# Weight casts by DMA issued one per up block instead of in batches between stages: a two-layer hybrid decoder trunk on eight cores

## The chip, the cores and the metric

One Trainium2 chip, all 8 cores, one launch. Each core computes one prompt sequence and 16 of the 128 sample sequences with a full copy of the weights; the cores exchange nothing. The metric is the device time in microseconds of the slowest core.

## What is computed

An inference step of a trunk with two layers, once for a prompt group (8 sequences of 2048 tokens, width 1024) and once for a sample group (128 sequences of 8 tokens, with states and caches). In outline, with float32 inputs:

```python
for layer in (0, 1):
    h = rmsnorm(x, pre_mix)
    if layer == 0:   # "even": gated linear attention next to a conv module (31 taps)
        y = concat(gla(h), conv_module(h)) @ w_out_even
    else:            # "odd": dilated window attention next to spatial gating
        y = concat(dilated_attn(h), u * mix(v)) @ w_out_odd
    x = x + rmsnorm(y, post_mix)
    up = rmsnorm(x, pre_ffn) @ w_up            # 1024 -> 2 * 2816
    g, val = split(causal_conv3(up))
    x = x + rmsnorm((gelu(g) * val) @ w_down, post_ffn)   # "ffn"
```

Outputs are the new activations, the recurrent and convolution states and the K/V caches (copied, shifted by 8 rows, for the sample group).

## The kernel before

**Stages.** Each core treats its prompt as four groups of 512 tokens, P0 to P3, and its sample tokens as one group of 128, S. A stage is one group through one sub-layer: even (layer 0), ffn 0, odd (layer 1), ffn 1. `STAGES` (line 66) orders them by hand: P0 and P1 go through all four sub-layers side by side (even P0, even P1, ffn0 P0, ffn0 P1, odd P0, odd P1, ffn1 P0, ffn1 P1), then P2, P3 and S in the same way. Every engine runs this list with its own instruction stream; semaphores tie them together.

**Weights.** The matmuls take bf16 weights in blocks of 8 x 128 rows by 512 columns (1 MB; some are 0.5 or 0.75 MB). `FIRST_USE` numbers the 51 blocks by first use: 0 to 7 are the even layer's, 8 to 24 the first ConvFFN's (up blocks G0_m and V0_m, W0, down blocks D0_..), 25 to 33 the odd layer's (O6, O0, O1, O2, O4, O3, O5, OO0, OO1), 34 to 50 the second ConvFFN's (G1_0 to W1, then six D1_..). Blocks 0 to 7 are cast on POOL. All others are cast by DMA: `pool_cast` (line 445) issues, from POOL's queue, one DMA per block that reads float32 from the input and writes bf16 to a scratch `wsc` in HBM (W0 and W1 take two). From there SP loads each block for each stage into one of four slots (`sp_load_w`, line 511, DMA at line 525), up to four blocks ahead, once the cast has landed and the slot's earlier block has been used.

**When casts are issued.** `CAST_UPTO` (line 442) gives for some stages the number of the block up to which POOL has issued casts at that stage's end. Up to block 17 they go out while POOL still casts the first weights itself (`pool_program`, line 2703). Then: blocks 18 to 27 at the end of POOL's work for even P0, 28 to 33 at the end of even P1, 34 to 41 at the end of ffn0 P0, 42 to 50 at the end of ffn0 P1.

**The ConvFFN stage.** It has 11 up blocks; each has two channel pairs j, each pair two projections of 8 matmuls (`pe_proj`, line 1208). ACT copies the raw result (line 1997) and writes the last tap (line 2000), DVE adds two taps per half (lines 2039, 2042) and multiplies (line 2048). POOL (`pool_ffn`, line 1832) copies two halo columns in before each pair (line 1846) and out after it (line 1855). ACT and DVE wait for these copies. Up blocks G and V serve two blocks b each, so a pair of loads is let go every second block. Then come six down blocks (line 1889). From P2 on, and in layer 1, POOL also issues one copy of a sample cache piece (line 471) behind each up block; the two first ConvFFN stages issue none.

**Tables.** In even P1, SP's queue also holds the making of the attention bias tables: `sp_odd_params` and `sp_tables` (lines 591 and 615) wait for small writes to HBM (LU, LD) and issue some 17 loads of short rows (512 bytes and 32 bytes) for them. They stand ahead of the next weight loads in SP's queue. POOL's part (`pool_tables`) comes ahead of its casts at the end of even P1, and waits for LD.

**The odd stage** writes each new K/V tile through one of two staging buffers `od_P_kvs` (DVE copy at line 2645, store from ACT's queue at line 2469); a buffer is overwritten once its store has landed.

Of the kernel before, what the change touches and what calls it, by code (L numbers as in the profile page):

```python
# [51 lines left out]
def first_row(name):  # L52

    return 128 * DOWN_K[int(name[-1])][0] if name[0] == "D" else 0
# [26 lines left out]
FIRST_USE = list(dict.fromkeys(n for _, n in WPLAN))  # L81
# [51 lines left out]
class Signal:  # L133
# [5 lines left out]
    def up(self, key, by=1):  # L139

        assert key not in self.marks, key
        self.value += by
        self.marks[key] = self.value
        return self.sem, by
# [294 lines left out]

CAST_UPTO = {("P", 0, "even", 0): 28, ("P", 1, "even", 0): 34, ("P", 0, "ffn", 0): 42, ("P", 1, "ffn", 0): len(FIRST_USE)}


def pool_cast(N, pool, upto):

    while N.cast_next < upto:
        j = N.cast_next
        N.cast_next += 1
        tn, l, kc, parts = N.blocks[FIRST_USE[j]]  # L450
        bi = N.bidx[FIRST_USE[j]]
        ncols = sum(p[2] for p in parts)
        sig = N.cast[j]
        for n, (d0, s0, n_) in enumerate(parts):
            r0 = first_row(FIRST_USE[j])
            src = N.dram[tn][l, r0:r0 + 128 * kc, s0:s0 + n_].rearrange("(k p) c -> p k c", p=128)
            dst = N.wsc[bi, :, 0:kc * ncols].rearrange("p (k c) -> p k c", k=kc)[:, :, d0:d0 + n_]
            pool.e.dma_start(out=dst, in_=src).then_inc(*sig.up((j, n), 16))
# [7 lines left out]
def pool_copy(N, pool, n):  # L466

    upto = min(N.copy_next + n, len(COPY_PIECES))
    while N.copy_next < upto:
        nm, cn, W, i, r0, n = COPY_PIECES[N.copy_next]  # L470
        pool.e.dma_start(out=N.dram[nm][i, r0:r0 + n, :], in_=N.dram[cn][i, 8 + r0:8 + r0 + n, :]).then_inc(*N["st_copy"].up(N.copy_next, 16))  # L471
        N.copy_next += 1
# [192 lines left out]
def pool_tables(N, pool):  # L665
    B, up = N.par, N["pool_par"].up
    pool.wait_ge(N["st_lu"], "d")
    pool.e.memset(B.tp[11][:], 0.0).then_inc(*up(("tp", 11)))
    pool.wait_ge(N["ld_late"], "all")
    pool.e.tensor_copy(out=tok(B.wx[0:8, 0:1, 0:1], 0, [[128, 4], [8, 16], [1, 8]]), in_=tok(B.wst[0:8, 0:1, 0:1], 0, [[128, 4], [0, 16], [1, 8]]))  # L670
    pool.e.tensor_copy(out=tok(B.revx[0:8, 0:1], 0, [[8, 16], [1, 8]]), in_=tok(B.Jrev[0:8, 120:121], 0, [[0, 16], [1, 8]])).then_inc(*up("revx"))
# [164 lines left out]
def load_x(N, eng, kind, g, tiles):  # L836
    for t in tiles:
        buf, sig = x_staging(N, kind, g, t)
        if (kind, g) != ("P", 0) and t >= 2:
            eng.wait_ge(N["pe_io"], ("x", kind, g, t - 2, 4))  # L840
        elif (kind, g) != ("P", 0):
            for who, mark in last_of_tile(kind, g, t % 2):
                eng.wait_ge(N[who], mark)
        eng.e.dma_start(out=buf[:], in_=dram_tile(N, "x", kind, g, t)).then_inc(*sig.up((kind, g, t), 16))
# [93 lines left out]
def pool_yout(N, pool, kind, g, tiles):  # L938
    for t in tiles:
        buf = N.tile1 if t % 2 else N.tile0  # L940
        pool.wait_ge(N["act_io"], ("y", kind, g, t, 4))
        pool.e.dma_start(out=dram_tile(N, "y", kind, g, t), in_=buf[:]).then_inc(*N["st_y%d" % (t % 2)].up((kind, g, t), 16))
# [6 lines left out]
def stage_before(place):  # L949
    i = STAGES.index(place)  # L950
    return STAGES[i - 1] if i else None


def stage_after(place):
    i = STAGES.index(place)
    return STAGES[i + 1] if i + 1 < len(STAGES) else None
# [9 lines left out]
def out_tiles(place, b):  # L966

    if place not in Y_OUT:
        return []
    return range(4) if b is None else [b - 2] if 2 <= b < 6 else []  # L970


def in_tiles(place, b, first):

    nxt = stage_after(place) if place else STAGES[0]
    if nxt is None or nxt[2] != "even":
        return []
    return range(x_tiles(nxt[0])) if b is None else [b - first] if first <= b < first + x_tiles(nxt[0]) else []
# [40 lines left out]
def pool_io(N, pool, place, b):  # L1019

    if out_tiles(place, b):
        pool_yout(N, pool, *Y_OUT[place], out_tiles(place, b))
    if in_tiles(place, b, 5):
        load_x(N, pool, *stage_after(place)[0:2], in_tiles(place, b, 5))
# [152 lines left out]
def wait_stage(N, eng, place):  # L1177

    prev = stage_before(place)
    if prev is not None:  # L1180
        eng.wait_ge(N["act_norm"], ("sq", "post") + prev + (7,))


def wait_kept(N, eng, place):

    if place[2] == "ffn":
        eng.wait_ge(N["pool_ffn"], ("halo", place[0], place[1], place[3], 21))
        if place[0] == "S":
            eng.wait_ge(N["st_sffn"], place[3])
    elif place[2] == "odd":  # L1190
        for n in range(2):
            eng.wait_ge(N["st_kv%d" % n], last_staged(place[0], place[1], n))
        if place[0] == "S":
            eng.wait_ge(N["st_vn"], 0)
# [114 lines left out]
def pool_even(N, pool, kind, g):  # L1309
# [26 lines left out]
    if (kind, g) == GROUPS[1]:  # L1336
        pool_tables(N, pool)
    pool_cast(N, pool, CAST_UPTO.get(place, 0))
    if place[1] == 1 or kind == "S":
# [463 lines left out]
def ff_names(kind, g, l):  # L1803
    return (kind, g, "ffn", l), (512 if kind == "P" else 128)
# [27 lines left out]
def pool_ffn(N, pool, kind, g, l):  # L1832
    place, T = ff_names(kind, g, l)
    B, own, up = N.ff[kind], N["pool_ffn"], N["pool_ffn"].up
    for b in range(11):
        for j in (2 * b, 2 * b + 1):
            u = B.up[j % 2]
            if j >= 2:
                pool.wait_ge(N["dve_ffn"], ("c2", kind, g, l, j - 2, 1))
                pool.wait_ge(own, ("halo", kind, g, l, j - 2))  # L1840
            else:
                wait_stage(N, pool, place)
                wait_kept(N, pool, stage_before(place))
            if kind == "P":
                pool.wait_ge(own, ("halo", kind, g - 1, l, j) if g else ("hal", -1, l))
                pool.e.tensor_copy(out=u[:, :, 0:2], in_=N.hal[l][:, j, :, :]).then_inc(*up(("in", kind, g, l, j)))  # L1846
            else:
                for gv in range(2):
                    pool.wait_ge(N["dve_ffn"], ("hs", l, 22 * gv + 16 * (j // 16)))
                    ins = pool.e.tensor_copy(out=u[:, gv, :, 0:2], in_=B.hs[:, gv * 22 + j, :].rearrange("p (i r) -> p i r", r=2))  # L1850
                ins.then_inc(*up(("in", kind, g, l, j)))
            pool.wait_ge(N["act_ffn"], ("raw", kind, g, l, j, 1))
            if kind == "P":
                pool.wait_ge(own, ("in", kind, g, l, j))
                pool.e.tensor_copy(out=N.hal[l][:, j, :, :], in_=u[:, :, T:T + 2]).then_inc(*up(("halo", kind, g, l, j)))  # L1855
            else:
                for gv in range(2):
                    ins = pool.e.tensor_copy(out=B.ho[:, gv * 22 + j, :, :], in_=u[:, gv, :, 8:10])
                ins.then_inc(*up(("halo", kind, g, l, j)))
        pool_io(N, pool, place, b)  # L1860
        if kind == "P" and (l or g >= 2):
            pool_copy(N, pool, 1)
    pool_cast(N, pool, CAST_UPTO.get(place, 0))
    if kind == "P" and (l or g >= 2):
        for half in range(2):
            for kb in range(2):
                pool.wait_ge(N["pe_ffn"], ("down", half, kb) + place)
                pool_copy(N, pool, 1)
# [344 lines left out]
def pool_odd(N, pool, kind, g):  # L2213
# [12 lines left out]
    else:  # L2226
        pool.wait_ge(N["pe_odd"], ("pv", "P", 3, len(att_pairs("P", 3)) - 1))
        pool.e.tensor_copy(out=B.identb[:], in_=N.ident[:]).then_inc(*up("identb"))
        for b in range(16):
            for part, t0, nt in CACHE_PARTS:  # L2230
# [6 lines left out]
                pool.e.tensor_copy(out=B.vc[b % 2][:, t0:t0 + nt, :], in_=B.cst[:, t0:t0 + nt, 256:512]).then_inc(*up(("vc" + part, b)))  # L2237
    pool_cast(N, pool, CAST_UPTO.get(place, 0))

# [463 lines left out]
def pool_program(N, pool):  # L2703
    load_x(N, pool, "P", 0, range(4))
    pool_params(N, pool)
    pool_first_weights(N, pool, range(4))
    pool_cast(N, pool, NDIRECT + 2)
    pool_first_weights(N, pool, [4, 5])
    pool_cast(N, pool, NDIRECT + 6)
    pool_first_weights(N, pool, [6])  # L2710
    pool_cast(N, pool, NDIRECT + 10)
    pool_first_weights(N, pool, [7])
    for kind, g, what, l in STAGES:
        if what == "even":
            pool_even(N, pool, kind, g)
        elif what == "odd":
            pool_odd(N, pool, kind, g)
        else:
            pool_ffn(N, pool, kind, g, l)
    pool_copy(N, pool, len(COPY_PIECES))  # L2720
    pool_yout(N, pool, "S", 0, range(1))
# [142 lines left out]
```

## Time and profile before

| | us |
|---|---|
| median of 3 runs | 2622.37 (2611.6 to 2815.65) |
| profiled execution, device time | 2613.4 |
| its span, slowest core (core 4) | 2611.8 |
| spans of the eight cores | 2571.2 to 2611.8 |
| mean granted clock of TensorE | 0.860 to 0.867 |

PE is busy in 2060.7 us of the span (79%), DVE in 1622.3, ACT in 1353.4, POOL in 534.6. Of the chain that ended last, 46% is PE, 17% DVE, 15% DMA and 10% issue. The profile is of the slowest core. A DMA share is the mean busy share of the core's 16 DMA engines; q0 is the queue that POOL issues to, q1 the one of SP. A time "to landing" runs from the issue of a DMA to its last completion.

### The profile page before, as it was taken

Reading aid. Unit: us, or ns where it says so; the run is one execution under the profiler, and the core shown is the slowest. Engines: PE = TensorE matmul, PEld = TensorE weight load, DVE = VectorE, ACT = ScalarE, POOL = GpSimd, SP = SyncE. Lnnn points to the kernel's source line nnn. Section 1 sums busy time; section 2 is a strip of 40 time slices with the busy share of each in tenths; the row PEclk is TensorE's granted clock in tenths of the full one; section 3 lists DMA queues with packets and bytes.
Section 4 is the critical chain, followed back from the end, with each engine's and each line's share of the span. In section 5 each row is a group of like instructions: output and inputs, shape, how many; then the busy total and the mean of one; then the engine's idle time right before and its main releaser. Section 6 shows DMA issues by size and latency. Waiting matters only on the chain.

```text
span 2611.8 us, 42014 instructions; the slowest of 8 cores (2571.2 to 2611.8 us)
## 1 busy us (share of the span) xinstructions
PE 2060.7 (79%) x12969; PEld 1092.5 (42%) x12969; DVE 1622.3 (62%) x2813; ACT 1353.4 (52%) x2709; POOL 534.6 (20%) x933
## 2 busy tenths in 40 slices
PE   5848758999797998985864359997979566799985
PEld 2323223444454444442322224445656356644454
DVE  3855956493456958377575779585555343395944
ACT  2354546575345857445444157575544332385843
POOL 3410101131001313011010103132010156431422
PEclk9968878999898999997986569998988855599987
DMA  8999984899957656576291636676564499666876
GB/s 239 210 129 166 139 103 155 184 195 179 181 132 186 222 184 225 170 178 144 97 168 53 192 122 216 205 216 216 200 155 142 129 313 322 230 218 207 239 207 214
DMA packets 136709, 482.15 MB, mean 185 GB/s; under 512 B 16051, under 2 KB 70621, under 8 KB 103059
## 3 DMA queue, kind: packets, MB, share of 16 engines
q1 hardware_dynamic: 77723, 322.12, 39.9%
q0 software_dynamic: 55744, 151.83, 30.2%
q10 hardware_dynamic: 3024, 5.51, 0.6%
q8 instruction: 111, 1.82, 0.3%
q14 instruction: 107, 0.88, 0.1%
HBM read 493.93 MB, written 156.33 MB: 249 GB/s over the span
## 4 chain that ended last, share of the span: by engine, by line
PE 46%; DVE 17%; DMA 15%; issue 10%; ACT 5%; SPq 4%; POOL 1%; DVEq 0%; ACTq 0%; POOLq 0%
PE ps L1208 19%; PE ps L1889 11%; DVE ffn_P_c0t L2039 4%; DMA od_S_cst<-c 3%; DMA wslot<-wsc 3%; PE ps L1243 3%; DMA tile<-xp 2%; PE ps L1497 2%; DVE ffn_P_act L2048 2%; DVE yT_P L1163 2%; DMA y_p<-tile 1%; DVE hT L1127 1%; PE ps L1072 1%; DMA p_kv<-od_P_kvs 1%; PE ps L2252 1%
## 5 line engine op out<-in xcount | busy, mean ns | idle before, releaser
L1208 PE MATMUL ps<-hT,wslot 128*128 128x512 bf16 (+1 forms) x4760 | 912.7, 353 | 101.2 <-DMA wslot<-wsc 43.9
L1208 PEld LDWEIGHTS ps<-hT,wslot 128*128 128x128 bf16 x4760 | 435.1, 100 | 565.7 <-issue 130.5
L1889 PE MATMUL ps<-ffn_P_act,wslot 128*128 128x512 bf16 x1408 | 318.5, 383 | 0.2
L2000 ACT ACTIVATE ffn_P_c0t<-ps,ffnp 128x512 f32<-128x512 f32 x352 | 277.2, 788 | 78.8 <-DVE ffn_P_act L2048 78.7
L2042 DVE SCALAR_TENSOR_TENSOR ffn_P_c0t<-ffn_P_up,ffnp,ffn_P_c0t 128x512 f32<-128x512 f32 x352 | 264.4, 751 | 37.3 <-DVE ffn_P_c0t L2039 0.9
L2039 DVE SCALAR_TENSOR_TENSOR ffn_P_c0t<-ffn_P_up,ffnp,ffn_P_c0t 128x512 f32<-128x512 f32 x352 | 262.1, 745 | 32.8 <-ACT ffn_P_c0t L2000 31.6
L1163 DVE TENSOR_TENSOR yT_P<-yT_P,rstd_post 128x512 f32<-128x512 f32 x128 | 86.2, 684 | 297.3 <-ACT rstd_post L1113 297.3
L1676 DVE SCALAR_TENSOR_TENSOR ev_P_cc<-ev_P_ub,cbp,ev_P_cc 128x512 f32<-128x512 f32 x360 | 253.0, 760 | 0.5
L1997 ACT COPY ffn_P_up<-ps 128x512 f32<-128x512 f32 x352 | 206.6, 587 | 44.6 <-PE ps L1208 44.1
L1889 PEld LDWEIGHTS ps<-ffn_P_act,wslot 128*128 128x128 bf16 x1408 | 138.7, 99 | 169.7 <-issue 8.7
L471 POOL DMA_DIRECT2D s_kv<-c x176 | 85.7, 488 | 454.0 <-PE ps L1451 221.1
L1855 POOL COPY hal<-ffn_P_up 128x4 f32<-128x4 f32 x176 | 104.7, 595 | 338.6 <-ACT ffn_P_up L1997 337.3
L1254 ACT COPY yT_P<-ps 128x512 f32<-128x512 f32 x128 | 76.4, 597 | 180.2 <-PE ps L1889 121.8
L1846 POOL COPY ffn_P_up<-hal 128x4 f32<-128x4 f32 x176 | 86.6, 492 | 327.2 <-ACT sq L1257 180.1
L1127 DVE SCALAR_TENSOR_TENSOR hT<-xT,gains,rstd_pre 128x512 bf16<-128x512 f32 x128 | 90.4, 771 | 80.8 <-ACT rstd_pre L1113 80.8
L1497 PE MATMUL ps<-ev_P_ub,ev_P_diag 128*128 128x512 f32 x248 | 130.0, 647 | 0.0
L2007 ACT ACTIVATE ffn_P_c0t<-ffn_P_c0t 128x512 f32<-128x512 f32 x176 | 112.3, 638 | 19.0 <-DVE ffn_P_c0t L2042 18.9
L2048 DVE TENSOR_TENSOR ffn_P_act<-ffn_P_c0t 128x512 bf16<-128x512 f32 x176 | 119.6, 683 | 1.2 <-ACT ffn_P_c0t L2007 1.2
L1257 ACT ACTIVATE sq<-ps 128x512 bf16<-128x512 f32 (+1 forms) x160 | 88.2, 551 | 20.0 <-PE ps L1138 20.0
L1166 DVE SCALAR_TENSOR_TENSOR xT<-yT_P,gains,xT 128x512 f32<-128x512 f32 x128 | 93.8, 743 | 0.0
L2612 DVE TENSOR_TENSOR od_P_pT<-od_P_esb,tabs 128x512 bf16<-128x512 f32 x99 | 64.3, 691 | 44.5 <-ACT od_P_esb L2531 36.4
L2329 PE MATMUL ps<-od_P_pT,v 128*64 128x128 bf16 x396 | 57.7, 338 | 32.3 <-DVE od_P_pT L2612 24.3
(342 smaller groups left out, 2880.3 us busy)
## 6 DMA issues: line engine op xcount, KB each, us to landing
wslot<-wsc SPq DMA_DIRECT2D x198, 1024.0 KB, 7.7
s_kv<-c POOLq DMA_DIRECT2D x128, 510.0 KB, 7.9
od_S_cst<-c SPq DMA_DIRECT2D x48, 1024.0 KB, 7.7
wsc<-w_up POOLq DMA_DIRECT2D x20, 1024.0 KB, 68.7
s_kv<-c POOLq DMA_DIRECT2D x32, 504.0 KB, 6.7
wslot<-wsc SPq DMA_DIRECT2D x20, 768.0 KB, 9.5
wslot<-wsc SPq DMA_DIRECT2D x25, 512.0 KB, 4.7
wstage<-w_in_even SPq DMA_DIRECT2D x10, 1024.0 KB, 16.9
```

The source lines that it names most:

```text
L1127: dve.e.scalar_tensor_tensor(out=N.hT[:, k, 0:T], in0=x[:, k, 0:T], scalar=N.gains[:, k, grow:grow + 1], in1=N.rstd_pre[:, 0:T], op0=ALU.m ...
L1163: dve.e.tensor_tensor(out=y[:, k, 0:T], in0=y[:, k, 0:T], in1=N.rstd_post[:, 0:T], op=ALU.mult).then_inc(*N["dve_norm"].up(("yT",) + place ...
L1208: mm = pe.e.matmul(ps[0:M, 0:T], lhsT=w[:, k, col0:col0 + M], rhs=N.hT[:, k, 0:T], start=(k == 0), stop=(k == 7))
L1497: pe.e.matmul(N.tap_bank[:, 0:512], lhsT=B.diag[j % 3][:], rhs=B.ub[:, 3, j:j + 512], start=(j == 0), stop=(j == 30), skip_group_check=Tru ...
L1676: ins = dve.e.scalar_tensor_tensor(out=cc, in0=uj, scalar=N.cbp[:, c, j:j + 1], in1=cc, op0=ALU.mult, op1=ALU.add)
L1889: mm = pe.e.matmul(N.down[o][:, 0:T], lhsT=w[:, j - k0, oc * 128:(oc + 1) * 128], rhs=B.act[:, j, :], start=(j == 0), stop=(j == 21))
L1997: act.e.copy(out=raw, in_=psv).then_inc(*up(("raw", kind, g, l, j, gv)))
L2000: act.e.activation(out=cd, in_=psv, func=AF.Identity, bias=N.ffnp[:, ch, prow + 3:prow + 4], scale=N.ffnp[:, ch, prow + 2:prow + 3]).then_inc(
L2007: act.e.activation(out=c0t[:, 0, :], in_=c0t[:, 0, :], func=AF.Gelu_apprx_tanh).then_inc(*up(("gel", kind, g, l, j - 1)))
L2039: dve.e.scalar_tensor_tensor(out=cd, in0=sh1, scalar=N.ffnp[:, ch, prow + 1:prow + 2], in1=cd, op0=ALU.mult, op1=ALU.add).then_inc(*up(("c ...
L2042: dve.e.scalar_tensor_tensor(out=cd, in0=sh2, scalar=N.ffnp[:, ch, prow:prow + 1], in1=cd, op0=ALU.mult, op1=ALU.add).then_inc(*up(("c2", ...
L2048: dve.e.tensor_tensor(out=B.act[:, j - 1, :], in0=c0t[:, 0, :], in1=c0t[:, 1, :], op=ALU.mult).then_inc(*up(("act", kind, g, l, j - 1)))
```

## The change

The batches at the ends of stages become smaller, and `pool_ffn` issues casts behind each up block in the stages that `CAST_UPTO` names. With it: blocks 18 to 24 at the end of even P0, 25 to 27 at the end of even P1, 28 to 38 one behind each of the 11 up blocks of ffn0 P0, 39 to 49 in the same way in ffn0 P1, and block 50 (D1_12) at the end of POOL's work for odd P0.

```diff
-CAST_UPTO = {("P", 0, "even", 0): 28, ("P", 1, "even", 0): 34, ("P", 0, "ffn", 0): 42, ("P", 1, "ffn", 0): len(FIRST_USE)}
+CAST_UPTO = {("P", 0, "even", 0): 25, ("P", 1, "even", 0): 28, ("P", 0, "ffn", 0): 39, ("P", 1, "ffn", 0): 50, ("P", 0, "odd", 1): len(FIRST_USE)}
...
                 ins.then_inc(*up(("halo", kind, g, l, j)))
         pool_io(N, pool, place, b)
+        if place in CAST_UPTO:
+            pool_cast(N, pool, CAST_UPTO[place] - 10 + b)
         if kind == "P" and (l or g >= 2):
             pool_copy(N, pool, 1)
     pool_cast(N, pool, CAST_UPTO.get(place, 0))
```

## Rows read from the trace of the kernel before

**Rows 1.** The chain of waits, 130 to 520 us (start, us, what).

```profile
383.83 2.62 SPq L525
...
386.61 16.54 DMA wslot<-wsc
```

**Rows 2.** PE's waits, 345 to 750 us (total, times, longest).

```profile
PE ps L1208 <- DMA wslot<-wsc: 38.1, 2, 35.1
PE ps L2383 <- DVE od_P_kvs L2645: 15.2, 1, 15.2
```

**Rows 3.** The chain of waits, 520 to 820 us.

```profile
687.14 17.17 DMA p_kv<-od_P_kvs
...
778.62 3.93 DMA p_kv<-od_P_kvs
```

**Rows 4.** Busy time by stretch: length, PE, PEld, DVE, ACT, POOL, clock, DMA share, GB/s.

```profile
345.00:384.00 39.00, 22.77 (x105) 10.02 (x103) 23.32 (x35) 20.26 (x33) 4.67 (x9) 0.84 0.82 89
405.00:470.00 65.00, 65.00 (x294) 29.10 (x293) 57.05 (x83) 54.61 (x90) 14.40 (x35) 0.97 0.37 128
510.00:597.00 87.00, 81.98 (x380) 36.86 (x378) 79.52 (x118) 65.59 (x112) 24.60 (x43) 1.00 1.02 199
```

**Rows 5.** POOL's timeline, 80 to 480 us: start, us, instruction, [idle before it].

```profile
82.69 3.50 POOL L458 DMA_DIRECT2D wsc<-w_up  x4
...
123.02 4.53 POOL L458 DMA_DIRECT2D wsc<-w_down  x5
132.38 0.84 POOL L458 DMA_DIRECT2D wsc<-w_down  x1 [4.84 <-issue]
142.98 0.84 POOL L458 DMA_DIRECT2D wsc<-w_in_odd  x1 [9.76 <-issue]
...
168.73 0.90 POOL L458 DMA_DIRECT2D wsc<-w_in_odd  x1 [14.62 <-issue]
...
312.84 3.35 POOL L458 DMA_DIRECT2D wsc<-w_in_odd  x4
...
470.09 6.90 POOL L458 DMA_DIRECT2D wsc<-w_up  x8
```

**Rows 6.** Landing of single casts issued at 83.4, 132.4, 168.7, 316.8, 475.3, 604.5 (maxima).

```profile
DMA to landing us min/median/max: 59.2/59.2/59.2
...
DMA to landing us min/median/max: 175.2/175.2/175.2
...
DMA to landing us min/median/max: 174.5/174.5/174.5
...
DMA to landing us min/median/max: 79.4/82.4/85.4
...
DMA to landing us min/median/max: 11.7/121.5/142.5
...
DMA to landing us min/median/max: 11.0/123.6/127.1
```

**Rows 7.** The DMA queues, 345 to 384 us: packets, MB, share of 16 engines.

```profile
q0 software_dynamic: 3467, 2.61, 57.3%
q1 hardware_dynamic: 3380, 0.82, 23.9%
```

**Rows 8.** Weight loads issued in 405 to 469 us, and in 478 to 597 us.

```profile
DMA to landing us min/median/max: 4.7/6.1/7.9
...
PE ps L1208: 3.0, 1
...
DMA to landing us min/median/max: 10.9/12.8/16.4
```

**Rows 9.** POOL's timeline in a later ConvFFN stage (P2, layer 0), 1563 to 1571 us.

```profile
1563.42 0.69 POOL L1855 COPY hal<-ffn_P_up 128x4 f32<-128x4 f32 x1 [1.49 <-ACT ffn_P_up L1997]
1564.05 0.49 POOL L471 DMA_DIRECT2D s_kv<-c  x1
...
1567.06 0.69 POOL L1855 COPY hal<-ffn_P_up 128x4 f32<-128x4 f32 x1 [1.49 <-ACT ffn_P_up L1997]
...
1570.69 0.69 POOL L1855 COPY hal<-ffn_P_up 128x4 f32<-128x4 f32 x1 [1.49 <-ACT ffn_P_up L1997]
```

## The prediction

> **What bounds the kernel now.** I read the granted clock and spans of the cores first, then the slices, then the chain of waits, and then only the stretch that the change touches. The change moves transfers of POOL's queue between about 130 us and 730 us; whatever it brings must come from a wait in that stretch, and the reader is to look there for idle time of PE that ends with a DMA. There are two such waits of size. The longest of the whole stretch is PE's for the third weight block of the first ConvFFN stage: 35.1 us out of the 38.1 us that PE waits for weights between 345 and 750 us [rows 2]. The chain says why it is late: SP is still issuing the loads of the bias tables and comes to the weight load only at 383.8 us; 2.6 us go with the issue, 16.5 us with the landing, and PE restarts at 403.2 us, having asked at 368 [rows 1]. The second is a wait of 15.2 us in the first prompt group's odd stage [rows 2]: DVE may not overwrite a K/V staging buffer before its store to HBM has landed, and where the chain has 17.2 us of that store it has only 3.9 us one group later [rows 3], when no cast is under way.
>
> The DMA engines explain both. They are 0.82 busy while SP issues tables (345 to 384 us), 0.37 busy from 405 to 470 us, when the first ConvFFN stage runs with an empty cast queue, and full (1.02) from 510 to 597 us, the second one's up blocks [rows 4]. So casts crowd the tables and the odd stage, and in between lie 65 us in which the engines have nearly two thirds of their time free.
>
> How the cast queue works can be read off POOL's timeline. Casts land in order of issue. Between 82.7 and 127.6 us POOL issues 15 casts, four at 82.69, four at 99.92, two at 121.52 and five at 123.02, and then sits still (the first and the last of these four groups stand in [rows 5]). The cast issued at 83.4 us lands 59.2 us later, at 142.6, and the next issue that had waited goes out at 142.98 [rows 5, 6]. So the queue takes 15 casts that have not landed, and a sixteenth blocks POOL.
>
> **The change part by part.** *(a) Three casts (O6, O0, O1; 2.5 MB of output) leave the end of the first even stage.* POOL stands blocked for these until 168.7 us [rows 5]; nothing on the path waits for POOL there, since its next work is clearing two small buffers. Worth 0. But the queue now ends with the cast issued at 132.4 us, which lands 175.2 us later, at 307.6 [rows 5, 6]. Before, the last of the three landed at 168.7 + 174.5 = 343.2 us [rows 6].
>
> *(b) At 312.8 us POOL issues three casts (2.5 MB) in place of six (4 MB).* Before, those six were served from 343.2 to 316.8 + 85.4 = 402.2 us, 59 us for 4 MB, 14.7 us per MB beside the tables [rows 5, 6]. The new three then run from 312.8 to about 350. The ConvFFN's first cast is issued when POOL has done block 0, about 363 us. So the table loads have the engines without casts for 5 us (307.6 to 312.8) and 13 us (350 to 363), where before there was none.
>
> What is that worth? Between 345 and 384 us the hardware queue with the tables took 23.9% of the engines' time and the casts 57.3% [rows 7]. Without casts the 39 us of work would need between 9.3 us (39 x 0.239, engines full) and 39 us (if something else sets its pace); taking out the casts' share alone leaves 39 x 0.427 = 16.7 us, a factor of 2.3. I take 2, near that middle, and keep 1 and 4.2 as ends. The tail to be worked off runs from 307.6 to 383.8, 76 us at the old pace. New: 5 us at double pace does 10, 37 us beside casts does 37, 13 us at double pace does 26; that is 73 by 363 us, and the last 3 beside the new cast end at about 366 us. SP is free 18 us earlier. The weight load took 16.5 us with four 1 MB loads let go at once [rows 1]; at 366 us only two of them have a free slot, and I allow 2 us less, between the 6.1 us of loads without casts [rows 8] and the 16.5. **Gain 20 us.** Ends: factor 1 gives 0; factor 4.2 frees SP at about 355 us, the load lands about when PE asks, and the whole 35 us goes.
>
> *(c) Eleven casts go into the first ConvFFN stage, one behind each block.* In POOL's queue each stands between the halo copy of the block's last channel pair and the next pair's copy-in; behind it wait ACT's raw copy and DVE's first tap. The issue costs 6.90 / 8 = 0.86 us [rows 5]. The cover: in a later ConvFFN stage a cache copy (0.49 us) is issued in exactly this place, and the halo copies still come 3.64 us apart across it and 3.63 us after it [rows 9]. In that rhythm POOL has about 0.9 us spare before the next copy-in, and DVE wants the result a channel pair (3.6 us) later. So 0.86 us is hidden; the issue of W1, in two parts, is 1.7 us and still inside. 0. If that cover were gone, 23 issues x 0.9 = 21 us would be added over both stages.
>
> The transfers are the dearer part. From 405 to 470 us weights landed after 6.1 us (at most 7.9) with the casts absent; from 478 to 597 us, with the queue always full, after 12.8 us (at most 16.4) [rows 8]. A pair of loads has two blocks of PE as cover, 64 matmuls of 65.00 / 294 = 0.22 us [rows 4], 14 us, and in that crowded stage PE lost 3.0 us in one wait [rows 8]. I expect the same in the first stage: **loss 3 us**, ends 0 and 7 (the three pairs that still follow, each 16.4 against 14).
>
> *(d) Eleven in the second ConvFFN stage, in place of a batch of eight at 470 us and ten issues at 597.7.* That stage was full of casts anyway and stays so: 0, ends -3 and +3. Is the queue ever full? Eight casts from 470 us needed until 475.3 + 142.5 = 617.8 us, about 18 us each beside weights [rows 6]. At that rate from about 398 us, of the 22 issues behind blocks some 9 or 10 have not landed at the last block, under 15: POOL is not blocked.
>
> *(e) The odd stage.* Before, the last cast landed at 604.5 + 127.1 = 731.6 us [rows 6], 44 us behind the point where the chain meets the store wait (687 us) [rows 3]. The new queue has 18.5 MB left from 398 us on, 17.75 without the last cast; the late batches went at (731.6 - 470) / 16.5 = 15.9 us per MB, by which 17.75 MB end near 680 us. The store wait comes at about 670 us in the new time. It falls to the 3.9 us of the next group if the queue is dry by then and stays if it is not. With one cast left at that point I take a third. **Gain 5 us**, ends 0 and 13. The last cast (D1_12), issued at the end of POOL's odd stage, is needed only in the next layer's ConvFFN, after the second group's odd stage. 0.
>
> Sum: -20 + 3 - 5 = -22 us on the profiled execution's 2613.4 us: 2591 us. The runs shown have a median of 2622.37 and a lowest of 2611.6 us, so the profiled one is at the quick end; between them (2613.4 - 22 and 2622.4 - 22 = 2600) I forecast **2594 us**.
>
> **The rivals.** *R1, the tail does not shrink.* The table loads are thousands of small rows and may be paced by their own handling; the engines were 18% idle beside the casts from 345 to 384 us [rows 4], which speaks for it. Against: the store wait, 17.2 us on the chain against 3.9 one group later [rows 3], shows how strongly casts slow another queue. Then (b) is 0, (c) +3, (e) -2 (all later by 20 us): 2614 us.
>
> *R2, the whole stall goes*, factor 4, and the odd stage is clear: -35 - 12 + 3: 2569 us. For it: the engine-time bound; against: the first three casts still cover half the tail.
>
> *R3, slower: the weight stream comes late.* Place: up blocks of both ConvFFN stages, eight pairs of loads. It decides from the point at which a pair lands later than its 14 us of cover; the median of 12.8 us is only 1 us short of it, the largest is 16.4 [rows 8]. With casts spread over both stages and 20 us a pair, 8 x 6 - 3 = 45 us are lost, against 25 gained: 2633 us. Against: the second stage carries a full queue now and loses 3 us.
>
> *R4, DVE pays for the casts' issue.* POOL's issue inside blocks would hold up DVE, which is busy 79.5 of 87 us in that stage [rows 4]. 23 issues x 0.9 us = 21 us: 2615 us. Rows 9 speak against it, as the rhythm stays 3.64 us across an issue.
> This is what a rule of the Trainium skill would make of it ("SBUF — State Buffer", section "SBUF: two separate sides"): DVE and GpSimd share one port pair, held for a whole instruction, and software descriptors are written through it, so whoever comes second stands still. By that rule the issue costs one of the two its time; by the trace nobody on the path pays.
>
> **How the numbers follow.** Forecast (2580 to 2606) 0.66, R1 0.14, R2 0.07, R3 0.08, R4 0.05. The range of 8 in 10 takes R2's edge below and R1 and R4 with some 8 us of the runs' scatter above: 2568 to 2622 us; R3 stays out. A difference of 2%, 52 us, is about what a measurement of this kernel can tell from none. Only R2 with more luck than priced passes it below, 0.03; only R3 with pairs beyond 20 us above, 0.02; 0.95 lies within.
>
> **What would show it.** Right: SP's first weight load behind the tables goes out near 366 us, and PE's longest wait for weights in the first ConvFFN stage falls from 35.1 to about 15 us; the DMA share from about 390 to 455 us is near 1; weights land there after some 13 us with at most a few us of PE waiting; POOL's casts between blocks show no idle time put down to issue; the queue is dry but for the last cast near 680 us and the store wait is shorter. Wrong: the first weight load still at 380 us or later (R1), many PE waits of 3 us and more for weights (R3), halo copies over 4 us apart (R4), or POOL standing before an issue in a block (a full queue).

## The result, and the profile after

| | before | changed |
|---|---|---|
| median, us | 2646.91 (4 runs, 2611.6 to 2815.65) | 2584.24 (4 runs, 2579.98 to 2703.02) |
| profiled execution, us | 2613.4 | 2588.07 |
| its spans by core, us | 2571.2 to 2611.8 | 2545.9 to 2586.5 |
| ratio | | 0.9883, 95% interval 0.9859 to 0.9908 |

The medians hold runs in which one die had a lower clock; the ratio leaves them out and is the number to go by. The changed kernel is 1.2% faster, some 30 us: less than 2%, but the interval, a quarter of a per cent to each side, lies well clear of 1. The forecast was 2594 us, a gain of 22.

Where the time went shows best if the trace is cut at the stages' ends. For each core I took the start of the last ACT step of each stage's closing norm (L1113 on `rstd_post`, 20 per core) and the differences between neighbours; the table is the mean over the eight cores of the profiled execution, in us. It stands here with the two experiments that matter most.

```
stage             before  changed  e1_batches  e2_spread_only
ffn0 P0            151.1    122.3       123.1           164.1
ffn0 P1            138.5    138.1       142.8           137.3
odd P0             100.3     98.8       101.4            88.2
odd P1              84.3     84.1        95.0            84.3
all the rest      2122.5   2124.2      2118.9          2115.0
mean span         2596.7   2567.5      2581.2          2588.9
```

Elsewhere no stage of the changed kernel is more than 2 us from its fellow before; in the other columns the later even stages scatter by up to 3.5 us. The whole gain, 28.8 of 29.2 us, lies in one stage, the first ConvFFN stage of the first group.

SP's timeline in the changed kernel (slowest core, core 1; start, us, instruction) answers to [rows 1]:

```profile
300.89 3.46 SPq L623 DMA_DIRECT2D tp<-LU  x4
304.40 17.21 SPq L627 DMA_DIRECT2D tp<-LD  x4
321.65 11.51 SPq L630 DMA_DIRECT2D near<-LD  x3
333.26 1.95 SPq L635 DMA_DIRECT2D tp<-LU  x1
335.25 11.60 SPq L638 DMA_DIRECT2D tp<-LD  x4
346.89 0.51 SPq L641 DMA_DIRECT2D tp<-LU  x1
347.76 8.11 SPq L525 DMA_DIRECT2D wslot<-wsc  x2
```

Seventeen table loads go out in 46.5 us, where the kernel before took 77, and the first weight load behind them leaves at 347.8 us and not at 383.8. These are the slowest cores, core 1 here and core 4 before; as means over the cores the loads take 46.5 and 74.5 us, and the last is out at 343.8 and 376.4 us. PE's waits from 345 to 750 us answer to [rows 2]:

```profile
PE ps L2385 <- DVE od_P_kvs L2647: 12.0, 1, 12.0
...
PE ps L1208 <- DMA wslot<-wsc: 4.8, 3, 2.4
```

Here `ps` L2385 is line 2383 of the kernel before, as the change adds two lines. The 35.1 us wait is gone altogether; three short ones are left. The store wait has hardly moved: 12.0 us here, 8.5 to 12.8 over the cores, and 8.6 to 15.2 before.

Busy time by stretch (length, PE, PEld, DVE, ACT, POOL, clock, DMA share, GB/s) answers to [rows 4]: the stretch behind the tables, the first stage's up blocks, the second's.

```profile
348.00:380.00 32.00, 31.52 (x147) 14.19 (x146) 18.66 (x29) 19.89 (x33) 5.10 (x10) 1.00 0.53 126
380.00:445.00 65.00, 61.67 (x278) 27.17 (x276) 61.36 (x90) 52.26 (x91) 27.83 (x45) 0.97 1.02 204
485.00:575.00 90.00, 85.84 (x398) 38.54 (x395) 83.72 (x124) 67.28 (x116) 33.75 (x55) 1.00 1.03 202
```

The DMA engines, 0.37 busy in the first stage's up blocks before, are full there now. POOL's timeline around a cast answers to [rows 9]. Before the copy-in of a pair without a cast POOL waits 0.94 us; before the one with a cast, the issue of 0.83 us takes most of that time:

```profile
519.66 0.68 POOL L1855 COPY hal<-ffn_P_up 128x4 f32<-128x4 f32 x1 [1.50 <-ACT ffn_P_up L1999]
521.29 0.52 POOL L1846 COPY ffn_P_up<-hal 128x4 f32<-128x4 f32 x1 [0.94 <-DVE ffn_P_c0t L2044]
523.30 0.69 POOL L1855 COPY hal<-ffn_P_up 128x4 f32<-128x4 f32 x1 [1.49 <-ACT ffn_P_up L1999]
523.93 0.83 POOL L458 DMA_DIRECT2D wsc<-w_up  x1
524.93 0.52 POOL L1846 COPY ffn_P_up<-hal 128x4 f32<-128x4 f32 x1 [0.17 <-DVE ffn_P_c0t L2044]
526.94 0.68 POOL L1855 COPY hal<-ffn_P_up 128x4 f32<-128x4 f32 x1 [1.49 <-ACT ffn_P_up L1999]
```

The halo copies stay 3.64 us apart. The last cast of the stage is issued at 567.6 us and takes 129.3 us to land (answering to [rows 6]), so the queue runs dry at 697 us, behind the odd stage's stores:

```profile
567.58 0.83 POOL L458 DMA_DIRECT2D wsc<-w_down  x1
```

```profile
DMA to landing us min/median/max: 129.3/129.3/129.3
```

### The profile page after: what moved, and what is told of

Same layout as the page of the kernel before. It is cut to its first block, busy times and chain, and to the rows that moved or that the text cites. A ratio compares the mean times of both kernels' runs of the same rounds, so it can differ in the third digit from the quotient of the medians.

```text
span 2586.5 us, 42014 instructions; the slowest of 8 cores (2545.9 to 2586.5 us)
## 1 busy us (share of the span) xinstructions
PE 2061.1 (80%) x12969; PEld 1094.5 (42%) x12969; DVE 1627.0 (63%) x2813; ACT 1352.9 (52%) x2709; POOL 540.4 (21%) x933
## 4 chain that ended last, share of the span: by engine, by line
PE 44%; DVE 21%; issue 13%; DMA 12%; ACT 5%; SPq 2%; POOL 1%; DVEq 1%; ACTq 0%; POOLq 0%
PE ps L1208 15%; PE ps L1891 10%; DVE ffn_P_c0t L2041 5%; PE ps L1243 3%; PE ps L1497 3%; DVE ffn_P_act L2050 3%; DMA od_S_cst<-c 3%; DMA wslot<-wsc 2%; DMA tile<-xp 2%; DMA wstage<-w_in_even 2%; DVE yT_P L1163 2%; DVE hT L1127 2%; DMA y_p<-tile 1%; DVE ev_P_cc L1676 1%; PE ps L1072 1%
## 5 line engine op out<-in xcount | busy, mean ns | idle before, releaser
L1208 PEld LDWEIGHTS ps<-hT,wslot 128*128 128x128 bf16 x4760 | 441.2, 101 | 534.2 <-issue 100.1
L1891 PEld LDWEIGHTS ps<-ffn_P_act,wslot 128*128 128x128 bf16 x1408 | 138.3, 98 | 168.3 <-issue 6.9
L2554 ACT COPY od_S_kTc<-ps 128x512 bf16<-128x512 bf16 x64 | 33.8, 532 | 89.9 <-PE ps L2407 89.2
```

Of the source, the lines that this page charges most:

```text
L1208: mm = pe.e.matmul(ps[0:M, 0:T], lhsT=w[:, k, col0:col0 + M], rhs=N.hT[:, k, 0:T], start=(k == 0), stop=(k == 7))
L1891: mm = pe.e.matmul(N.down[o][:, 0:T], lhsT=w[:, j - k0, oc * 128:(oc + 1) * 128], rhs=B.act[:, j, :], start=(j == 0), stop=(j == 21))
```

## The experiments

Theory A said that the gain is the table loads, which meet fewer casts; theory B that it is the use of the engines' free time behind the up blocks. Ratios are to the kernel before, run beside each on the same chip.

**e1_batches: the new limits, but no cast behind an up block.**

```diff
         pool_io(N, pool, place, b)
-        if place in CAST_UPTO:
-            pool_cast(N, pool, CAST_UPTO[place] - 10 + b)
```

> The limits of the changed kernel are kept, but the casts of the two ConvFFN stages go out in a batch at each stage's end (11 and 11) and none behind an up block. Theory A (the gain is the table loads that meet fewer casts between 300 and 350 us, so that PE's 35 us wait for the third weight block goes): SP's last table load goes out near 347 us as in the changed kernel, that wait stays under 5 us, weights in the first ConvFFN stage land after 6 to 8 us again, time 2580 to 2592 us. Theory B (the gain is the use of the engines' free time behind the up blocks, which empties the queue before the odd stage): the time goes most of the way back, 2600 us or more. By both, the store wait of the first odd stage is that of the kernel before or longer (15 us), as 11 casts are issued 60 us ahead of it.

Measured: 0.9965 (0.9933 to 0.9998), median 2603.51 us. By A I expected 2580 to 2592 us, by B 2600 or more. That median is no case for B, for it mixes two things. In the profiled execution cores 6 and 7 had a granted clock of 0.81 from 520 to 600 us, where core 5 had 1.00, and their second ConvFFN and first odd stages were 8 to 21 us longer than those of the other six; the four executions in which no core's mean clock was below 0.86 took 2590.7 to 2593.4 us, at A's upper end. The stage table above shows the same. The first ConvFFN stage keeps its whole gain (123.1 us): A is right about where it comes from. But 11 + 11 casts in batches end later (the last of them lands at 725 to 755 us over the cores; in the changed kernel the last cast from behind an up block does at 684 to 698). Over the six cores with a full clock the second odd stage takes 98.2 us, 14.1 more than in the changed kernel, and the two stages before it are within 0.5 us (138.3 and 99.3); the 142.8 and 101.4 of the table come from cores 6 and 7. PE's waits on core 3 from 560 to 800 us, here and in the changed kernel:

```profile
PE ps L2383 <- DVE od_P_kvs L2645: 24.6, 2, 12.6
```

```profile
PE ps L2385 <- DVE od_P_kvs L2647: 12.7, 2, 11.8
```

The second value is the number of waits: with batches, core 3 pays for its stores fully in both odd stages. (On cores 6 and 7, which came to the second one some 20 us later, the wait there is 0.8 us.) Casts taken from the tables have to be served somewhere; spread, they use engines that are free, in batches they arrive at the stores. So the two halves of the change belong together: the limits win 28 us, and the spreading keeps about 14 of it from being given back.

**e2_spread_only: the old batches at the even stages, the rest spread.**

```diff
-CAST_UPTO = {("P", 0, "even", 0): 25, ("P", 1, "even", 0): 28, ("P", 0, "ffn", 0): 39, ("P", 1, "ffn", 0): 50, ("P", 0, "odd", 1): len(FIRST_USE)}
+CAST_UPTO = {("P", 0, "even", 0): 28, ("P", 1, "even", 0): 34, ("P", 0, "ffn", 0): 45, ("P", 1, "ffn", 0): len(FIRST_USE)}
```

> The batches at the ends of the even stages are those of the kernel before (up to 28 and 34), and only the rest is spread behind the up blocks (34 to 44 in the first, 45 to 50 in the last six blocks of the second). Theory A: the table loads meet the casts of before, PE's wait for the third weight block stays 28 to 36 us; only the odd stage's store wait shrinks (the queue is dry near 670 us, ahead of the stores at 687), from 15 to 4 us; time 2600 to 2608 us, 0.2% to 0.6% under before. Theory B: 2595 us or less.

Measured: 1.0006 (0.9961 to 1.0051), 2608.04 us. The store wait goes as expected, to 0.8 to 1.3 us over the cores, and the odd stage with it (88.2 us). But PE's wait for the third block does not stay, it grows, to 30 to 49 us (mean 42, before 32). The slowest core's waits:

```profile
PE ps L1208 <- DMA wslot<-wsc: 47.7, 3, 43.6
...
PE ps L2385 <- DVE od_P_kvs L2647: 0.8, 1, 0.8
```

In the kernel before, the casts ran out at 402 us, while the four weight loads were on their way; here those of the up blocks follow without a gap, and the first weight load takes 24.5 to 29.1 us over the cores in place of 15.3 to 19.4. Twelve us won in the odd stage, thirteen lost here.

**e3_no_cast_at_tables and e4_three_early: how the tables depend on the casts they meet.** In e3 no cast is issued at the end of the second even stage; in e4 the three go back to the end of the first.

```diff
-... ("P", 0, "even", 0): 25, ("P", 1, "even", 0): 28, ("P", 0, "ffn", 0): 39, ("P", 1, "ffn", 0): 50, ...
+... ("P", 0, "even", 0): 25, ("P", 0, "ffn", 0): 36, ("P", 1, "ffn", 0): 47, ...        # e3
+... ("P", 0, "even", 0): 28, ("P", 0, "ffn", 0): 39, ("P", 1, "ffn", 0): 50, ...        # e4
```

> No cast at the end of the second even stage: the first ConvFFN stage casts blocks 25 to 35, the second 36 to 46, the odd stage's end 47 to 50. Between about 300 and 355 us the cast queue is empty. Theory A1 (the table loads alternate with casts packet by packet): the 17 table loads go out in 25 to 38 us instead of 46 (changed) and 77 (before), and since PE's wait is gone already, the time is that of the changed kernel, 2575 to 2590 us. Theory A2 (the table loads have a pace of their own near 46 us and the casts of before only added to it): 44 us or more. The casts in the queue at the odd stage are 3.5 MB fewer, so by either the store wait should fall from 12 towards 6 us.

> The three casts O6, O0 and O1 go back to the end of the first even stage and none is issued at the end of the second; the rest is as in the changed kernel. The cast queue is busy from before until about 340 us and then empty until the ConvFFN's first block. By A1 what counts is the bytes of casts that the tables meet, not where they were issued: 2.5 MB as in the changed kernel, but met in the first 40 us and none after, so the last table load goes out at 345 to 355 us, the wait for the third block stays under 6 us, and the time is within 6 us of the changed kernel's, 2578 to 2592. If instead what counts were that POOL stands blocked to 168 us in the even stage (rival C), the time would go back towards before, over 2600 us.

Measured: e3 0.9923 (0.9887 to 0.996), e4 0.9904 (0.9875 to 0.9933); both intervals overlap the changed kernel's. A1's forecast of the loads is the nearer one and A2 falls, by more than I had written. SP's timeline in e3 (slowest core):

```profile
292.12 3.02 SPq L623 DMA_DIRECT2D tp<-LU  x4
295.18 6.20 SPq L627 DMA_DIRECT2D tp<-LD  x4
301.42 5.05 SPq L630 DMA_DIRECT2D near<-LD  x3
306.57 0.38 SPq L635 DMA_DIRECT2D tp<-LU  x1
306.99 3.16 SPq L638 DMA_DIRECT2D tp<-LD  x4
310.19 0.51 SPq L641 DMA_DIRECT2D tp<-LU  x1
```

18.6 us for the same 17 loads (16.2 to 23.2 over the cores, mean 19.1). In the stretch of the table loads the cast queue (q0) moved (packets, MB, share): in the kernel before (core 4, 306.5 to 383.7), changed (core 1, 300.9 to 347.4) and e4 (core 0, 306.6 to 341.7):

```profile
q0 software_dynamic: 6792, 5.45, 59.3%
```

```profile
q0 software_dynamic: 3120, 2.62, 46.9%
```

```profile
q0 software_dynamic: 2086, 1.57, 39.4%
```

With 0, 1.57, 2.62 and 5.45 MB of casts the loads take 18.6, 35.1, 46.5 and 77.2 us: about 18.6 us of their own and 10.5 to 10.8 us for each MB that they meet ((77.2 - 18.6) / 5.45 = 10.8; 27.9 / 2.62 = 10.6; 16.5 / 1.57 = 10.5). That these four cores agree so closely is in part luck. As means over all cores the same sum gives 9.9 (before), 10.3 (changed) and 10.4 us (e4), and for single cores of the changed kernel, which all meet 2.6 to 2.85 MB, the loads take 43.4 to 51.2 us. So it is about 10 us per MB. That engines take turns packet by packet, as A1 has it, is a picture that fits; no run tests it. Rival C falls too: in e4 POOL is blocked in the even stage as before, and the gain is there.

And once SP is in time, more is worth nothing. In e3 the last table load is out at 314 us (mean of the cores), 30 us earlier than in the changed kernel, and the time is no better. What holds SP now is the weight slot: its first weight load leaves at 340 to 347 us in e3 and at 339 to 349 us in the changed kernel, since SP waits for PE's last matmul on the slot's earlier block (L1243). For e3, slowest core, SP's next line and its wait:

```profile
342.59 0.34 SPq L525 DMA_DIRECT2D wslot<-wsc  x1
```

```profile
SPq L159 <- PE ps L1243: 39.1, 2, 31.8
```

(L159 is the helper that records every wait.) That also says how much there was to win. In the kernel before the tables ended at 376 us, some 32 us behind the point at which, by e3, the slot comes free (344 us), and PE's wait was 32.0 us, both as means over the cores.

Two expectations missed. In e3 I had counted 3.5 MB fewer casts ahead of the odd stage; but the ConvFFN stages issue the same number, and the queue is dry at 679 to 689 us, hardly earlier. The store wait is 10.0 to 15.3 us and not 6, and the second odd stage, beside the four casts issued at the first one's end, takes 87.7 us, 3.6 more. In e4 the last table load went out at 335 to 342 us and not at 345 to 355.

**e9_deep_queue: the kernel before with 11 casts in place of 6 at the tables.**

```diff
-... ("P", 1, "even", 0): 34, ...
+... ("P", 1, "even", 0): 39, ...
```

> The kernel before, with 11 casts (28 to 38, 9 MB) in place of 6 (4 MB) at the end of the second even stage, the later batches so much smaller. Theory A1 (table loads and casts alternate packet by packet, so it counts for how long casts are met, not how many stand in the queue): the table loads meet casts all the time already, so their 77 us (70 to 77 over the cores) stay; but the weight loads behind them now meet casts to the end and land after 25 us or more in place of 16.5, so PE's wait grows from about 33 to 42 to 50 us, as in the run that only spread the casts; the store wait is as before or shorter. 2605 to 2625 us, 1.00 to 1.006. Rival (depth of the queue slows the other queue): the tail grows to 90 us or more and the time by 20 us or more.

Measured: 1.0093 (1.0059 to 1.0126), 2639.27 us. The table loads take 77.7 to 81.6 us on seven cores and 88.6 on core 3 (mean 80.9), where I had written that the 70 to 77 us stay and the kernel before has a mean of 74.5. That is nearer A1 than the rival (90 us or more), but all eight are longer. They also meet more bytes of casts, 6.36 MB for 5.61 as means, and at 10 us per MB this is about the difference. The first weight load lands after 23.6 to 35.7 us, where I had written 25 or more. PE waits 37 to 59 us (mean 50, and I had 42 to 50), the stage takes 169.6 us, and the ratio is over my bound of 1.006. The direction is A1's, the size was too small.

**e6_two_halves: twice the issues on POOL, the same bytes.**

```diff
-            pool.e.dma_start(out=dst, in_=src).then_inc(*sig.up((j, n), 16))
+            if j >= 28:
+                pool.e.dma_start(out=dst[:, 0:kc // 2, :], in_=src[:, 0:kc // 2, :]).then_inc(*sig.up((j, n, "a"), 16))
+                pool.e.dma_start(out=dst[:, kc // 2:kc, :], in_=src[:, kc // 2:kc, :]).then_inc(*sig.up((j, n), 16))
```

> As the changed kernel, but each cast from block 28 on is issued as two DMAs of half the rows: twice the issues on POOL behind each up block (1.7 us in place of 0.85, W1 3.4), the same bytes. Theory P (POOL's issue lies in its spare time behind a block, about 3 us before ACT or DVE miss the next copy): the two ConvFFN stages keep their 122 and 138 us to within 2 us, time as the changed kernel within 5 us. Rival R4 (DVE or ACT pays for POOL's issue): 23 more issues of 0.85 us, 10 us more in each of the two stages, 20 us in all, 2600 us or more. Should the queue hold a number of DMAs and not of rows, POOL would block in the second stage, where about 10 casts (now 20 DMAs) have not landed, and its issue gaps would show it.

**e7_changed_again** ran beside it as its measure.

> The changed kernel once more, as the measure for the two runs beside it: 0.985 to 0.992 of the kernel before, the whole gain in the first ConvFFN stage of the first prompt group (about 122 us between the ends of its neighbours' norms in place of 151).

Measured: e7 0.9907 (0.9892 to 0.9922), as expected; e6 0.9935 (0.9918 to 0.9953), some 5 to 7 us more than e7, where I had allowed 5. But not where R4 has it: the two ConvFFN stages take 123.6 and 137.3 us (e7: 122.5 and 137.3); what is lost is 4.1 us in the first odd stage (103.2 for 99.1). The stores wait 15.9 us there and not 11.5, as means, though the queue is dry at about the same time (681 to 692 us, e7 675 to 689); why more DMAs of the same bytes hold the stores longer, no run shows. POOL's timeline in e6, two issues of 0.74 us behind a block:

```profile
535.24 0.69 POOL L1859 COPY hal<-ffn_P_up 128x4 f32<-128x4 f32 x1 [1.49 <-ACT ffn_P_up L2003]
535.87 0.74 POOL L459 DMA_DIRECT2D wsc<-w_down  x1
536.60 0.74 POOL L460 DMA_DIRECT2D wsc<-w_down  x1
537.33 0.72 POOL L1850 COPY ffn_P_up<-hal 128x4 f32<-128x4 f32 x1
538.88 0.69 POOL L1859 COPY hal<-ffn_P_up 128x4 f32<-128x4 f32 x1 [0.83 <-ACT ffn_P_up L2003]
```

Still 3.64 us from halo copy to halo copy. POOL did not block in the second stage either, with up to 21 DMAs issued and not landed.

**e5_down_later, e8_down_in_next_ffn, e10_down_split: can the store wait be had as well?** All three take the last five down blocks of layer 1 out of the queue ahead of the first odd stage. e5 casts them at that stage's end, e8 behind the first five up blocks of the ConvFFN stage that uses them, e10 two in the one place and three in the other.

```diff
-... ("P", 1, "ffn", 0): 50, ("P", 0, "odd", 1): len(FIRST_USE)}
+... ("P", 1, "ffn", 0): 46, ("P", 0, "odd", 1): len(FIRST_USE)}     # e5
+... ("P", 1, "ffn", 0): 46}                                          # e8
+        if place == ("P", 0, "ffn", 1) and b < 5:
+            pool_cast(N, pool, 47 + b)
+... ("P", 1, "ffn", 0): 46, ("P", 0, "odd", 1): 48}                  # e10
+        if place == ("P", 0, "ffn", 1) and b < 3:
+            pool_cast(N, pool, 49 + b)
```

> As the changed kernel, but the second ConvFFN stage casts only blocks 39 to 45 (in its first seven up blocks), and 46 to 50 (five down blocks, 4.5 MB) go out in a batch at the end of POOL's first odd stage. Theory D (the store wait of the first odd stage is there because casts are still under way; what is left is paid by whoever comes next): the queue holds 4.5 MB less when the stores come, the wait of 12 us falls to 1 to 3 us and the stage from about 99 to 88 to 91 us; the batch is issued near 690 us, takes some 45 to 60 us and ends about when the second group's stores come (745 us), so that stage loses 0 to 6 us: in sum 4 to 11 us faster than the changed kernel, 2560 to 2576 us or 0.982 to 0.986. Rival (the store wait is the stores' own): no difference to the changed kernel.

> As the changed kernel, but blocks 46 to 50 (the last five down blocks of layer 1) are cast one behind each of the first five up blocks of the stage that uses them first (layer 1's ConvFFN of the first group), after both odd stages. Theory D (casts under way cost only where stores or table loads stand in the way, and nothing behind up blocks): the first group's odd stage falls from 99 to about 88 us as in the run that moved them behind it, the second group's stays at 84, and the ConvFFN stage keeps 123 us to within 3: 8 to 12 us faster than the changed kernel, 0.986 to 0.988 of before. Rival: the down blocks land too late for that stage's down projections (each cast some 15 us, the last issued near 40 us into the stage and landed by 90, needed from about 85), PE waits there, and the stage loses what the odd stage won, 130 us or more.

> As the changed kernel, but of the last five down blocks of layer 1, 46 and 47 (1.75 MB) are cast at the end of POOL's first odd stage and 48 to 50 (2.75 MB) behind the first three up blocks of the ConvFFN stage that uses them. Theory D: the first odd stage falls from 99 to about 88 us; two casts issued at 677 us are landed by 705, before the second group's stores, whose stage keeps 84 to 86; the three in the ConvFFN stage share its queue with the cache copies but are needed only in the second half of the down projections: 123 to 127 us. In sum 5 to 10 us faster than the changed kernel, 0.985 to 0.989 of before. Rival, from the run with all five there (156 us in place of 123): already three casts beside the cache copies make weights or the casts themselves late, the stage takes 133 us or more and the gain is gone, 0.990 or worse.

| stage, us | e7 (changed) | e5 | e8 | e10 |
|---|---|---|---|---|
| odd P0 | 99.1 | 88.2 | 88.6 | 88.3 |
| odd P1 | 84.2 | 93.5 | 84.7 | 84.3 |
| ffn1 P0 | 123.3 | 123.1 | 156.5 | 139.6 |
| ratio | 0.9907 | 0.9906 | 0.9994 | 0.9897 |
| interval | 0.9892 to 0.9922 | 0.9889 to 0.9924 | 0.9966 to 1.0023 | 0.9881 to 0.9912 |

All three win some 11 us in the first odd stage, so the store wait is the casts' doing, and the rival of e5 falls. None keeps them. e5 gives 9.3 us back one stage later, where I allowed 0 to 6. In e8 and e10 the stage goes the way of my rival and not of theory D: PE waits for down blocks (L1893, which is line 1889 of the kernel before) that were cast too late. By the ratio e10 is no slower than the changed kernel, and no faster. The slowest cores' waits from 780 to 960 us, e8 and then e10:

```profile
PE ps L1893 <- DMA wslot<-wsc: 16.6, 1, 16.6
PE ps L1208 <- DMA wslot<-wsc: 12.5, 3, 5.8
```

```profile
PE ps L1893 <- DMA wslot<-wsc: 9.7, 1, 9.7
PE ps L1208 <- DMA wslot<-wsc: 7.7, 2, 4.3
```

There was no version that is clear of the changed kernel.

## Why the prediction came out as it did

*The wait to look at* was the right one: PE's wait for the third weight block held nearly the whole gain, on every core (25 to 38 us before, mean 32.0; after, no single wait for weights between 335 and 740 us is over 3.1 us on any core).

*Step (a)*, three casts away from the first even stage for nothing: right. POOL goes on to its memsets at 129.9 us in place of 169.6, and the two even stages keep their time (mean 212.3 and 144.5 us, before 210.8 and 143.8).

*Step (b), the table loads*, had the right mechanism and one term too small: the factor without casts. I took 2, and kept 4.2 as an end; e3 shows 77.2 / 18.6 = 4.1, the end that came from the engines' time alone. SP was free at 347 us on the slowest core, not 366; since the weight load then landed after 7.5 us (two loads, few casts), PE's 35 us wait shrank to waits of up to 2.4 us, not to 15, and the stage gained 28.8 us where I had written 20, less the 3 of (c). This was my R2 in the part that concerns the stall, to which I had given 0.07. With 4.1 in place of 2 my division of the tail gives 47 us from 307.6 us on, and the tail was 46.5, but the parts are not right: casts were under way in 44.8 of these 46.5 us (302.5 to 347.3 on core 1), 17.9 us per MB and not 14.7, and the pace beside them was not the old one, which I had kept. The sum per MB fits the runs, the old pace per us does not. The rest is that the tail began at 297.3 us and not at 301.9 (means); kernels with the same early casts begin it anywhere from 291.6 to 301.6, so this is no part of the change that the runs show.

*Step (c), the casts in the first ConvFFN stage.* That the issue is hidden was right, and has room to double (e6). The loss of 3 us to slower weights did not come: 122.3 us with the casts spread, 123.1 without (e1). PE does wait for weights now and then, 2 us at a time, but the stage is no longer for it; DVE is busy for 61.4 of its 65 us there, and I take it that its pace covers such waits, which no run tests by itself. R3, late weights, and R4, DVE paying, both fall.
The Trainium skill ("SBUF — State Buffer", section "SBUF: two separate sides"), named beside R4, ties the lock to DVE operations in a 2-port mode, or with two SBUF inputs against a GpSimd operation that reads SBUF; the prediction left these conditions out. DVE's taps and its multiply here (lines 2039, 2042 and 2048 of the kernel before) have two SBUF inputs each. With 1.5 us of issue behind a block the rhythm stays at 3.64 us, so nobody on the path paid; whether the lock was at work anywhere here is not shown.

*Step (d)*, the second ConvFFN stage unchanged and the queue never full: right, 138.1 us for 138.5, and the one gap before an issue is 0.21 us.

*Step (e), the odd stage*, was sized too well: 1.5 us (98.8 for 100.3) and not 5. Two things are behind it. The queue was dry at 697 us and not at 680: the 19.75 MB from 365.8 us on went at 16.8 us per MB and not at the 15.9 that I took from the late batches of the kernel before. And PE came to the stores at 659.5 us and not at 670, since the whole stall was gone. That the queue is dry by 680 would not have been enough: in e7 it is dry at 675 to 689 us, about as forecast, but PE comes at 650 to 656 us, and the wait is still 9.4 to 14.0 us. The stage before had gained more, so the stores came earlier into the casts.

What the prediction did not see is the other side of the change. I priced the spreading at +3 - 5 us against the kernel before. Against its real alternative, the same casts in batches, it is worth about 14 us, all in the second odd stage (e1), which the prediction does not price. The forecast time came out near since the two errors of size, +9 in (b) and +3 in (c) against -3.5 in (e), partly met: 29 us measured as the mean over the cores, 22 forecast. Nearness of the time is thus in part luck. The prediction also put what a measurement can tell at about 2%; the interval tells 1.2% from nothing.

## What to carry to other kernels

A bulk transfer in one queue slows short-row loads in another by the bytes that are served beside them, here about 10 us for each MB; look for the stretch where small loads stand ahead of something that PE needs, and move bulk out of it. What is moved must be served elsewhere, so move it into stretches with a low DMA share and count to the end of the backlog, not to the issue. Look also for what holds the same load next (here the weight slot, free at about 344 us): it bounds the gain, and freeing SP another 30 us earlier was worth nothing. In the same way, deferring casts once more only moved the wait to the next stage or made the weights late.

## What the runs showed of the hardware

- The 17 table loads, some 5,400 to 6,450 packets in the stretches shown, take 18.6 us alone and 77 us beside 5.45 MB of casts, though by bytes they are 2.1 MB. As means over the cores the casts cost them 9.9 us for each MB in the kernel before (5.6 MB), 10.3 in the changed one (2.7 MB) and 10.4 in e4 (1.8 MB).
- The reverse is much milder: loads with 8 KB rows (weights) beside a full cast queue mostly landed in 11 to 16 us in place of 6, and in the changed kernel neither of the two ConvFFN stages became longer. Only where four of them were let go at once with PE already waiting did it show: the first landed after 15 to 19 us in the kernel before, and after 24 to 36 us in e2 and e9.
- The software queue took 11 casts of up to 1 MB in one go without a block (e1). In the kernel before POOL stood still with 15 casts and two small writes not landed. It is no fixed number of DMAs: with the casts cut into halves (e6) up to 21 had not landed and nothing blocked.
- The casts themselves were served at 14.7 us per MB from 343 to 402 us in the kernel before, of which the tables fill the first 40 us; at 17.9 beside the tables of the changed kernel (core 1); and at 16.8 beside its two ConvFFN stages and the odd stage.
